# Two-layer recurrent trunk on one core: other places for the inverse parts in the second layer's chunk loop

### What is the reference?

```python
def rwkv7_recurrence(r, log_w, k, v, kk, a, s0):
    def step(s, inp):
        r_t, lw_t, k_t, v_t, kk_t, a_t = inp
        s_kk = jnp.einsum('bhik,bhk->bhi', s, kk_t)
        s = (s * jnp.exp(lw_t)[:, :, None, :]
             - s_kk[..., :, None] * (kk_t * a_t)[..., None, :]
             + v_t[..., :, None] * k_t[..., None, :])
        return s, jnp.einsum('bhij,bhj->bhi', s, r_t)
    s_fin, o = lax.scan(step, s0.astype(f32), (...))
    return jnp.moveaxis(o, 0, 1), s_fin
```

### What was edited?

```diff
-            order = ("o", "on", "ononononono", "o")[slot]
+            order = ("o", "n", "o", "ononon", "", "", "ononoo")[slot]
...
-            if slot == 3:
+            if slot == 6:
                 for _ in streams.get(n + 1, ()):
                     pass
...
                 mm.then_inc(*O2.pe.done(f"R{n}"))
+            go_on(1)
+            if n > 0:
                 pe.wait_ge(*O2.act.at(f"o{n - 1}"))
...
                 mm.then_inc(*O2.pe.done(f"oR{n}"))
-            go_on(1)
+            go_on(2)
             pe.wait_ge(*O2.act.at(f"R{n}"))
...
             mm.then_inc(*O2.pe.done(f"U{n}"))
-            go_on(2)
+            go_on(3)
...
             mm.then_inc(*O2.pe.done(f"o{n}"))
-            go_on(3)
+            go_on(4)
+            go_on(5)
+            go_on(6)
```

More of the change, by code:

```diff
@@ L2885, in dve_chunk @@
                 *O2.dve.done(f"H{n}"))
-            go_on(3)
+            go_on(4)
+            go_on(5)
+            go_on(6)
         def pool_chunk(pool, n, go_on):
-            for slot in range(4):
+            for slot in range(7):
                 go_on(slot)
```

### What does the profiler show before the change?

One profiled execution on the slowest core, in us unless ns is written; L12 is line 12 of the kernel. 1 busy time (PEld: TensorE's weight loads), 2 busy tenths in 40 slices (PEclk: granted clock), 3 DMA queues, 4 the chain that ended last, 5 costly groups with the idle time before them and its releaser, 6 DMA issues.

```text
span 1907.1 us, 43023 instructions
## 1 busy us (share of the span) xinstructions
PE 1761.4 (92%) x18617; PEld 1668.8 (88%) x18617; DVE 982.5 (52%) x1407; ACT 722.4 (38%) x953; POOL 218.0 (11%) x307
## 2 busy tenths in 40 slices
PE   7999879799999999997999888878899999999997
PEld 6999877699999999997888777865599999999997
DVE  4476774644433444446788545533644442444444
ACT  4353353355521222333566223223445531222243
POOL 1042551000000000020060112112100000000000
PEclk8999988899999999998999968777899999999999
DMA  4322141332232223330222300010143232223321
GB/s 130 89 67 54 49 107 47 84 111 84 87 106 67 85 85 101 85 104 23 79 67 67 80 4 4 4 36 13 33 106 114 87 107 78 67 88 101 88 67 58
DMA packets 234669, 138.95 MB, mean 73 GB/s; under 512 B 4720, under 2 KB 229360, under 8 KB 234528
## 3 DMA queue, kind: packets, MB, share of 16 engines
q1 hardware_dynamic: 226784, 116.73, 21.4%
q0 software_dynamic: 4864, 15.90, 3.3%
q10 hardware_dynamic: 2880, 4.21, 0.6%
HBM read 128.66 MB, written 8.16 MB: 72 GB/s over the span
## 4 chain that ended last, share of the span: by engine, by line
PE 80%; DVE 8%; ACT 5%; issue 4%; POOL 2%; DMA 1%; ACTq 0%; SPq 0%; DVEq 0%; POOLq 0%
PE ps L351 62%; PE ps L1881 2%; PE ps L2505 1%; PE ps L1628 1%; DVE w_rest L320 1%; ACT w_head L315 1%; PE ps L1862 1%; PE ps L2473 1%; PE ps L1169 1%; POOL mix L984 1%; PE ps L1093 1%; PE ps L2462 1%; PE ps L2801 1%; PE ps L1900 1%; POOL mix L985 0%
## 5 line engine op out<-in xcount | busy, mean ns | idle before, releaser
L351 PE MATMUL ps<-x_split,w_head 128*128 128x272 f32 (+1 forms) x5312 | 897.5, 291 | 25.7 <-DVE x_split L1418 8.5
L351 PEld LDWEIGHTS ps<-x_split,w_head 128*128 128x128 f32 x5312 | 761.3, 191 | 39.9 <-issue 27.4
L351 PE MATMUL ps<-x_split,w_rest 128*128 128x272 f32 (+1 forms) x2656 | 554.2, 290 | 0.0
L315 ACT ACTIVATE w_head<-w_raw 128x1024 fp32r<-128x1024 f32 (+1 forms) x205 | 227.1, 1108 | 580.8 <-PE ps L351 564.3
L351 PEld LDWEIGHTS ps<-x_split,w_rest 128*128 128x128 f32 x2656 | 419.9, 191 | 0.0
L320 DVE TENSOR_TENSOR w_rest<-w_raw,w_head 128x1024 fp32r<-128x1024 f32 (+1 forms) x205 | 268.2, 1308 | 173.2 <-ACT w_head L315 173.1
L351 PE MATMUL ps<-hidden_split,w_head 128*128 128x272 f32 x1408 | 233.2, 287 | 0.0
L351 PEld LDWEIGHTS ps<-hidden_split,w_head 128*128 128x128 f32 x1408 | 198.0, 188 | 0.0
L351 PE MATMUL ps<-hidden_split,w_rest 128*128 128x272 f32 x704 | 145.3, 287 | 0.0
L1459 DVE TENSOR_TENSOR hT<-hT,ps 128x544 f32<-128x544 f32 (+1 forms) x40 | 28.8, 721 | 161.2 <-PE ps L351 161.2
L351 PEld LDWEIGHTS ps<-hidden_split,w_rest 128*128 128x128 f32 x704 | 110.1, 188 | 0.0
(11 more groups left out here) (454 smaller groups left out, 2147.0 us busy)
## 6 DMA issues: line engine op xcount, KB each, us to landing
w_raw<-in_w_ffn_gate SPq DMA_DIRECT2D x44, 512.0 KB, 3.8
w_raw<-in_w_ffn_up SPq DMA_DIRECT2D x44, 512.0 KB, 3.8
w_raw<-in_w_ffn_down SPq DMA_DIRECT2D x32, 704.0 KB, 4.6
w_raw<-in_w_in_even SPq DMA_DIRECT2D x29, 512.0 KB, 3.9
w_raw<-in_w_ple_gate SPq DMA_DIRECT2D x16, 512.0 KB, 4.1
w_raw<-in_w_out_even SPq DMA_DIRECT2D x8, 512.0 KB, 4.0
w_raw<-in_rw_wr SPq DMA_DIRECT2D x8, 512.0 KB, 4.0
w_raw<-in_rw_wk SPq DMA_DIRECT2D x8, 512.0 KB, 4.0
```

The lines of the kernel that those rows point to most:

```text
L315: act.activation(wh[:, s, 0:kt * P], raw[:, s, 0:kt * P], ACT.Copy).then_inc(head_ok[s], 1)
L351: mm = pe.matmul(ps[:, 2 * s + h, 0:half.stop - half.start], w[:, s, k * P:(k + 1) * P], x[:, k, half], start=first and k == 0, stop=k == ...
```

### What were the times without the change?

| | |
|---|---|
| time, median of 3 (lowest, highest) | 1906.39 us (1905.3, 1907.33) |
| profiled execution, its time | 1908.84 us |
| its span | 1907.1 us |
| TensorE busy over the span | 1761.4 us (92%) |
| output products (L2801), first and last start | 1136.8 and 1290.5 us |
| mean granted clock of TensorE over the span | 0.935 |

### What was predicted before the run?

TensorE's order was taken to bound the chunk loop; 1.0 + 0.3 - 0.4 = 0.9 us a chunk, times about 7 chunks, made 6 us, so 1912 us, between 1897 and 1922 us 8 times in 10.

### Faster or slower?

The edit cost 0.66% of the run time.

The kernel after takes 1918.84 us (median of six runs, 1910.56 to 1920.88); six runs of the kernel before beside it took 1905.24 us (1903.55 to 1907.33). The ratio is 1.0066, with a 95% interval of 1.0051 to 1.0082: slower by about 13 us. The profiled execution of after is the fastest of its six, 1910.56 us; its span is 1908.8 us.

A forecast was written before the change was run, and what follows sets the result against it.

The forecast's parts named there:

- the chunk loop is bound by TensorE's list: Chunk loop: TensorE busy 16.88 of 19.60 us, VectorE 10.04; only less waiting or longer full clock shortens a chunk.
- the keys would wait about 1.0 us a chunk for the eviction of the values: Behind the state product: transposed keys, replacing the output product there, wait for the values' eviction, about 1.0 us more.
- the wait for the eviction of O, 0.62 us, would stay: Behind the state product: O's eviction takes 1.29 us and costs TensorE 0.62 us already; claimed unchanged.
- O would start 0.3 us later: Behind the state product: A's eviction follows two VectorE state steps of about 0.69 us each, delaying O about 0.3 us.
- the earlier scores would save 0.4 us a chunk: Head of the chunk: earlier aT' removes P2's transpose wait, 0.78 us in one of two chunks, on average 0.4 us.
- nothing is won by bringing the state steps forward: VectorE's state steps: already hidden under the keys and av, so bringing them forward earns nothing.
- the sum of 0.9 us a chunk: Whole chunk: 1.0 + 0.3 - 0.4 = 0.9 us, times about 7 chunks, 6 us slower.
- Its four terms: Per chunk: keys' wait 1.0 us more, O's eviction wait unchanged, O 0.3 us later, P2's transpose wait 0.4 us less.
- The way to a faster kernel that the prediction named: A, X3', O at full clock save 2.0 us a chunk, 14 us, ending about 1898 us; faster by over 0.2%: 0.33.
- The warning beside it: More gaps near the chunk's end may bring the half clock into av, R and oR, then at full speed; no size.

### Why was the prediction right?

The main cause of the loss of about 13 us is that A, O, the transposed values and the transposed keys were moved behind the state product. There O, the values and the keys each wait for VectorE's eviction of the one before, and only two short products of the inverse, 0.62 us each, are left in TensorE's list to run under those evictions. With only that half of the change the kernel took 1919.11 us, as with all of it (1918.84 us); with only the other half, the scores of the chunk after next between the two products with the state and the fifth level behind both, it took 1905.25 us, as before (1905.24 us). Idle time of TensorE in the chunk loop rose by 15.3 us, and 7.4 us of that is one wait that the kernel before did not have, the keys for the eviction of the values.

Point by point:

- That the chunk loop is bound by TensorE's list, so that only its waits and its clock matter: right in the main. In the profiled execution the loop is 9.8 us longer, 15.3 us of idle time more and 5.5 us of busy time less; that alone is only a division of the time, but with the new waits taken out again, by moving those parts back, the loss was gone. Behind the state product the changed kernel is an exception: there VectorE's steps set the pace.
- That the keys would wait about 1.0 us a chunk for the eviction of the values, 7 us in 7 chunks: it came to 7.4 us.
- That the wait for the eviction of O, 0.62 us, would stay: it grew, from 4.3 to 6.7 us in the loop. At the full clock the one product that fills this gap, the fourth level's P, is over sooner (0.62 us in place of 1.02 us), while VectorE takes 1.29 us as before. In the trace of the kernel with the earlier scores alone both cases stand side by side: with that product at 1.02 us the wait is 0.62 us, with it at 0.61 us the wait is 0.99 us.

```profile
1129.77 0.61 PE L2462 MATMUL ps<-odd_quad 64*64 64x32 f32 x32
...
1131.37 0.66 PE L2479 MATMUL ps<-ident,mix 128*128 128x128 f32 x4 [0.99 <-DVE odd_quad L2721]
...
1210.35 1.02 PE L2462 MATMUL ps<-odd_quad 64*64 64x32 f32 x32
...
1211.99 0.66 PE L2479 MATMUL ps<-ident,mix 128*128 128x128 f32 x4 [0.62 <-DVE odd_quad L2721]
```

- That O would start 0.3 us later because the eviction of A stands behind VectorE's two state steps: right in kind, too small in size. The wait was 5.9 us in 7 chunks, 0.8 us each; the estimate took A at the half clock, about 1 us, and it ran at the full clock in 0.69 us. With the eviction of A put ahead of the two state steps, that wait fell to 2.3 us: so 3.6 us went with the two state steps, and the other 2.3 us are the plain wait for A's eviction, which the estimate had left out. The wait for the eviction of O fell to 2.5 us, a new one of 2.0 us for ScalarE's third-level X came up ahead of it, and the kernel took 1914.83 us, 4.0 us less than the change, which is within the spread of the runs.
- That the earlier scores would save 0.4 us a chunk: the wait they were to remove, second-level P for its transpose, did go, but it was 1.6 us in the loop, in two chunks. And VectorE now does the first mask and transpose ahead of the fifth level's, so that TensorE waits 3.6 us in the loop for masked P where it had waited 0.3 us. That term had the wrong sign, 1.7 us lost in place of 2.8 us won. It does not set the outcome: this half alone cost nothing that could be measured.
- That nothing is won by bringing the state steps forward, since the keys and the next product hid them already: consistent with the measured loss; it was not run by itself.

So the sum of 0.9 us a chunk, 6 us, and 1912 us had the right cause and came out at half the size: the measured loss is 13.6 us between the medians. Its four terms, 6.3 us in 7 chunks, measured 7.4 + 2.4 + 5.9 + 1.7 = 17.4 us of waiting. The range of 1897 to 1922 us held the time by its width, and not because the sizes were right. What was mis-sized is the hand-over behind the state product. It was added up one eviction at a time, with TensorE still slow, and it is one chain: in a typical chunk, from the end of the state product to the next chunk's first product, the profiled kernel takes about 7.5 us, and TensorE stands idle for 3.1 us of that, in three waits of 1.05, 0.98 and 1.09 us.

The way to a faster kernel that the prediction named, the clock back at full speed for A, X3' and O, did happen in the trace: that stretch ran at 1.00 in place of 0.50 in the chunk shown, O in 1.16 us in place of 1.99 us, and O did so in all seven chunks. It brought no 2.0 us a chunk, because TensorE no longer sets the pace there; it reaches the next eviction sooner and waits longer. The warning beside it, that the half clock may move to the start of the next chunk, also came true in some chunks: a chunk's first product took 1.13 us, at the half clock, in four of the eight prompt chunks, and in two before; with only the half of the change that carries the loss, in five.

What stays open is how much the clock gives back on average. It was 0.81 in the loop of the profiled execution of the change and 0.77 in that of the half that carries the loss, with nearly the same waits. In both O ran at the full clock, so the difference lies in the rest of the chunk; one trace each does not tell a rule from chance.

### What carries over to other kernels?

Where parts share a buffer and each waits for the eviction of the one before, their place is ahead of or between independent products, so that something runs under each eviction; put together at the end of a chunk they form a chain whose length is the evictions' and not TensorE's. Before moving a part, look also at the lists of the engines that evict it: what stands ahead of it there (here two state steps of 0.69 us) is added to its wait. And in a chain of evictions a product that runs under one of them gains nothing from a faster clock (0.41 us less of it was 0.37 us more of waiting here), so idle time per stage says more than busy time.

### What did the runs show of the hardware that was not expected?

One program's time differs from run to run along with its clock. The kernel after took 1910.56 us at a mean granted clock of 0.942, and between 1914.41 and 1920.88 us at 0.935 or 0.936 in its other five runs; in the profiled one the first layer, which the change does not touch, already ran at 0.94 from 100 to 400 us, where the kernel before had 0.91. The Trainium skill, "TensorE: Matmul & The Clock Gate", section "Part 1: The HAM clock gate (the "warmup" mystery)", says that the point at which the clock rises varies from run to run of one kernel. These runs agree as far as their mean clock shows it: the one at 0.942 is 4 to 10 us faster than the five others. The mean clock is not all of it, since two runs at 0.936 took 1914.41 and 1919.54 us. A difference of a few microseconds in one trace is therefore read from the waits of the stage that was changed, and not from the span.
